# A hybrid decoder trunk on one core: the first eight convolution outputs in two halves of the contraction, and later outputs over more banks

### What is the reference?

```python
c_act = jax.nn.silu(c)
mod = c_act @ ada_w[i] + ada_b[i]                    # 6 x 1024 values a layer
sh1, sc1, g1, sh2, sc2, g2 = jnp.split(mod, 6, axis=-1)
h = rms_norm(x, tok_norm[i]) * (1 + sc1) + sh1       # needs sc1, sh1 alone
b_gate, c_gate, v = jnp.split(h @ w_in, 3, axis=-1)  # "conv_in": 3072 outputs
u = c_gate * v
y = (b_gate * causal_conv3(u)) @ w_out               # "conv_out"
x = x + g1 * y
h = rms_norm(x, ch_norm[i]) * (1 + sc2) + sh2
x = x + g2 * peer_mixer(h, ...)                      # most of the time
```

### What was edited?

- The ada rows are ordered so that the first eight hold scale and shift of the first four of eight input blocks, the next eight those of the other four.
- The first eight panels are loaded as eight half panels: a slot holds the first (later the second) half of the contraction for two outputs. TensorE multiplies the four first-half entries, then the four second-half entries, into eight half banks that stay open between.
- Normalisation is done in two halves, on ScalarE (high) and VectorE (low).
- The outputs from the ninth on take banks in turn (0, 1, 2, and some others at first), and each waits for a count of evacuations. The copy of the c gate goes from VectorE to ScalarE, into two buffers.
- In the load order, each group of three ada rows now follows a group of three panels; the panels of the group are the same as before, the ada rows stood before them.

```diff
+SPLIT = 4
+SPLIT_PAIRS = ((0, 1), (2, 4), (3, 5), (6, 7))
+CONV_BANK = {8: (0, 2), 9: (1, 5), 10: (2, 6), 11: (3, 8), 12: (0, 9), 13: (1, 10), 14: (2, 11)} | {
+    j: (j % 3, j - 2) for j in range(15, 24)}
...
-            for j in range(1, KB):
-                load_ada(j, KB + j, j % ADA)
-            for j in range(KB // 2):
-                load_ada(KB + j, j, (KB + j) % ADA)
-            for j in range(2):
-                load_panel("conv_in", j)
-            for j in range(KB // 2, KB):
-                load_ada(KB + j, j, (KB + j) % ADA)
-            for j in range(2, RAW):
-                load_panel("conv_in", j)
-            with sp.Fori(0, 2) as it:
-                for b in range(4):
-                    for j in range(3):
-                        load_ada(it * 12 + (16 + 3 * b + j), it * 12 + (16 + 3 * b + j), (16 + 3 * b + j) % ADA)
-                    for j in range(3):
-                        load_panel("conv_in", 3 * b + j + RAW, 12, it)
+            row_of = lambda n: (0 if n % 8 // 4 else KB) + n // 8 * 4 + n % 4
+            for n in range(2, KB):
+                load_ada(n, row_of(n), n % ADA)
+            for j, rows in enumerate(((), (8, 9), (10, 11), (12, 13, 14, 15))):
+                load_half(j, 0)
+                for n in rows:
+                    load_ada(n, row_of(n), n % ADA)
+            for b in range(8):
+                for j in range(3 * b, 3 * b + 3):
+                    if j < SPLIT:
+                        load_half(j, 1)
+                    else:
+                        load_panel("conv_in", RAW + j)
+                for n in range(16 + 3 * b, 19 + 3 * b):
+                    load_ada(n, n, n % ADA)
...
-            busy(PAN[0], 50)
-            first_pair(norm_hi, norm_ready, 0, lambda p: wait_panel("conv_in", p), fill=5)
-            for j in range(2, 24):
-                full_panel("conv_in", j)
+            busy(PAN[0], 20)
+            pe.wait_ge(rstd0_copied, 1)
+            half_weights_hi(0, 0)
+            half_weights_hi(1, 0)
+            half_weights_lo(0, 0)
+            half_weights_lo(1, 0)
+            for i in range(2, SPLIT):
+                half_weights_hi(i, 0)
+                half_weights_lo(i, 0)
+            busy(ps[4], 8)
+            for i in range(SPLIT):
+                half_weights_hi(i, 1)
+                half_weights_lo(i, 1)
+            for j in range(2 * SPLIT, 24):
+                pe.wait_ge(evac["conv_in"], CONV_BANK[j][1] + 2)
+                hi_then_lo(conv_product(j), "conv_in", j, norm_act)
...
                     if b:
                         ada_row(15 + 3 * b, 12, it, 3 * b - 1)
-                    wait_product("conv_in", 12 * it + 3 * b)
-                    dve.tensor_copy(c_sb, PAN[3 * b % 2][:, 0:T]).then_inc(evac["conv_in"], 1)
+                    n = 4 * it + b
                     ada_row(16 + 3 * b, 12, it, 3 * b)
                     dve.drain()
-                    wait_product("conv_in", 12 * it + 3 * b + 1)
-                    dve.tensor_tensor(u_pad[:, 2:2 + T], PAN[(3 * b + 1) % 2][:, 0:T], c_sb, ALU.mult
-                                      ).then_inc(evac["conv_in"], 1)
+                    wait_product("conv_in", conv_entry(3 * n + 1))
+                    dve.wait_ge(c_copied, n + 1)
+                    dve.tensor_tensor(u_pad[:, 2:2 + T], conv_product(3 * n + 1), c_sb[n % 2], ALU.mult
+                                      ).then_inc(evac["conv_in"], 2)
```

More of the change, by code:

```diff
@@ L47 @@
 HI_LEAD = HI - 1
+SPLIT = 4
+SPLIT_PAIRS = ((0, 1), (2, 4), (3, 5), (6, 7))
+SPLIT_PLACE = {j: (i, half) for i, pair in enumerate(SPLIT_PAIRS) for half, j in enumerate(pair)}
+CONV_BANK = {8: (0, 2), 9: (1, 5), 10: (2, 6), 11: (3, 8), 12: (0, 9), 13: (1, 10), 14: (2, 11)} | {
+    j: (j % 3, j - 2) for j in range(15, 24)}
+CONV_HIGH_AT = {11: 0, 13: 1, 16: 2, 18: 3}
 ADA = 6
@@ L110 @@
 MLA_ORDER = (3, 4, 5, 6, 0, 1, 2)
-PAIRS_IN_ORDER = ("conv_in", "conv_out", "sel0", "mla_in", "mla_out", "sel1")
+PAIRS_IN_ORDER = ("conv_out", "sel0", "mla_in", "mla_out", "sel1")
 QB_ORDER = (4, 5, 0, 1, 2, 3)
@@ L180, in program @@
         sq = arena[:, 0:2048]
-        c_sb = arena[:, 2048:2048 + T]
+        c_sb = [arena[:, a:a + T] for a in (2048, 2304)]
+        first_norm = arena[:, 4096:4096 + KB * T]
         conv_t = arena[:, 3072:3072 + T]
@@ L255, in program @@
         conv_sum = ps[7][:, T + 2:T + 14]
-        conv_ps = [ps[3 + k % 2][:, k % 4 // 2 * T:(k % 4 // 2 + 1) * T] for k in range(KB)]
+        conv_ps = [ps[4][:, k % 2 * T:(k % 2 + 1) * T] if k < KB // 2 else ps[3 + k % 2][:, k % 4 // 2 * T:(k % 4 // 2 + 1) * T]
+                   for k in range(KB)]
         sq_part = ps[4][:, 0:T]
@@ L291, in program @@
         gains0 = sem("first_gains_ready")
-        by_gain = sem("x_by_gain_ready")
+        c_copied = sem("c_gate_copied")
         x_ready = sem("x_ready")
@@ L380, in ring, with conv_product, conv_entry @@
             return i % RAW, i % LO, it * step + 16 * (i // RAW + 1), it * unroll + (i + 1)
+        def conv_product(j):
+            bank, half = SPLIT_PLACE[j] if j < 2 * SPLIT else (CONV_BANK[j][0], 0)
+            return ps[bank][:, half * T:(half + 1) * T]
+        def conv_entry(j):
+            return SPLIT + SPLIT_PLACE[j][0] if j < 2 * SPLIT else j
         @block.sync
@@ L393, in load_panel, with load_half @@
                 load(pan_in, it * unroll + (DENSE[stage] + j), stage, j, unroll, it, width)
+            def load_half(i, half):
+                slot, _, _, n = ring("conv_in", SPLIT * half + i)
+                first, second = SPLIT_PAIRS[i]
+                sp.wait_ge(lo_done, n)
+                sp.dma_start(raw[:, slot, :].rearrange("p (o n) -> p o n", o=2),
+                             pan_in[first:second + 1:second - first, :, half * D // 2:(half + 1) * D // 2].rearrange("o p n -> p o n")
+                             ).then_inc(landed[slot], 16)
             def load_ada(n, row, slot):
@@ L456, in _ @@
             load_ada(0, KB, 0)
+            load_ada(1, KB + 1, 1)
             sp.dma_start(xT[:], xT_in).then_inc(s_const, 16)
@@ L1009, in _, with half_products, half_weights_hi, half_weights_lo @@
             spread_rstd(1)
-            busy(PAN[0], 50)
-            first_pair(norm_hi, norm_ready, 0, lambda p: wait_panel("conv_in", p), fill=5)
-            for j in range(2, 24):
-                full_panel("conv_in", j)
+            busy(PAN[0], 20)
+            pe.wait_ge(rstd0_copied, 1)
+            def half_products(i, half, w, x):
+                slot = ring("conv_in", SPLIT * half + i)[w]
+                ready = ((norm_hi, norm_ready)[x]) if i == 0 and w == 0 else None
+                for k in range(KB // 2):
+                    if ready is not None:
+                        pe.wait_ge(ready, half * KB // 2 + k + 1)
+                    for o in range(2):
+                        c = (o * (KB // 2) + k) * P
+                        mm = pe.matmul(conv_product(SPLIT_PAIRS[i][o]), (w_hi, w_lo)[w][:, slot, c:c + P],
+                                       norm_act[x][half * KB // 2 + k],
+                                       start=(half + w + x + k + o == 0), stop=False,
+                                       skip_group_check=True)
+                return mm
+            def half_weights_hi(i, half):
+                pe.wait_ge(hi_done, ring("conv_in", SPLIT * half + i)[3])
+                half_products(i, half, 0, 0)
+                half_products(i, half, 0, 1)
+            def half_weights_lo(i, half):
+                pe.wait_ge(lo_done, ring("conv_in", SPLIT * half + i)[3] + RAW)
+                half_products(i, half, 1, 0).then_inc(pan_done, 1)
+            half_weights_hi(0, 0)
[12 more added lines that the diff above has]
+                hi_then_lo(conv_product(j), "conv_in", j, norm_act)
             conv_pair()
@@ L1053, in normalise @@
                 for k in range(KB):
-                    act.wait_ge(scaled, KB * (n - 1) + k + 1)
+                    act.wait_ge(scaled, KB * (n - 2) + k + 1)
                     c = l * 48 + s0 * KB + k
@@ L1247, in _, with first_normalise, copy_c_gate @@
             nc.scalar.copy(rstd[:, T:2 * T], STAT[:, T:2 * T]).then_inc(rstd0_copied, 1)
-            for j in range(2):
-                split_hi("conv_in", j)
[L1250 to L1263, removed]
+            def first_normalise(half):
+                act.wait_ge(gains0, half + 1)
+                act.wait_ge(by_rstd, half + 1)
+                for k in range(half * KB // 2, (half + 1) * KB // 2):
+                    nc.scalar.activation(act_hi[:, k * T:(k + 1) * T], act32[:, k * T:(k + 1) * T],
+                                         ACT.Identity, bias=mod[:, k:k + 1], scale=gain[:, k:k + 1]).then_inc(norm_hi, 1)
+            split_hi("conv_in", 0)
+            first_normalise(0)
+            for j in range(1, SPLIT + 1):
+                split_hi("conv_in", j)
+            first_normalise(1)
+            def copy_c_gate(b):
```

(53 more changed lines are left out.)

### What does the profiler show before the change?

How to read it: one execution, slowest core, us unless ns; L and a number is a source line. 1 busy time by engine, 2 the same in 40 slices (tenths; PEclk the granted TensorE clock), 3 DMA queues, 4 the chain that set the end, 5 groups by cost and what they waited for, 6 DMA issues and landing times.

```text
span 1878.6 us, 37381 instructions
## 1 busy us (share of the span) xinstructions
PE 1856.1 (99%) x12427; PEld 1646.2 (88%) x12427; DVE 1449.9 (77%) x2801; ACT 998.4 (53%) x1578; POOL 1034.2 (55%) x508
## 2 busy tenths in 40 slices
PE   8999999999999999999999999999999999999998
PEld 7999998888888888887789999988888888888887
DVE  6757998899878977797765489977886678666866
ACT  4354565555555555554465645555555555555553
POOL 3877557767776676100063575677787777771000
PEclk8999999999999999999998999999999999999999
DMA  8987657889888988787632576567787778777764
GB/s 345 362 270 252 209 135 185 231 225 247 236 235 231 278 229 242 245 282 233 228 112 85 173 243 191 137 157 183 184 204 184 192 189 219 189 190 213 228 191 140
DMA packets 222024, 399.45 MB, mean 213 GB/s; under 512 B 84192, under 2 KB 131680, under 8 KB 221536
## 3 DMA queue, kind: packets, MB, share of 16 engines
q1 hardware_dynamic: 137856, 383.21, 63.1%
q0 software_dynamic: 55296, 0.22, 7.3%
q10 hardware_dynamic: 28768, 14.68, 2.7%
HBM read 382.11 MB, written 15.93 MB: 212 GB/s over the span
## 4 chain that ended last, share of the span: by engine, by line
PE 93%; DVE 3%; DMA 1%; ACT 1%; issue 1%; POOL 0%; DVEq 0%; SPq 0%; ACTq 0%; POOLq 0%
PE bank L685 36%; PE bank L670 18%; PE bank L675 9%; PE bank L649 6%; PE bank L654 6%; PE bank L650 6%; PE bank L716 1%; PE bank L704 1%; PE bank L732 1%; PE bank L529 1%; DVE w_lo L1451 1%; PE bank L509 1%; DMA raw<-in_v_panels 1%; PE bank L511 1%; PE bank L510 1%
## 5 line engine op out<-in xcount | busy, mean ns | idle before, releaser
L1421 POOL DMA_INDIRECT gates_of_tile<-g_t,place x384 | 754.4, 1964 | 321.3 <-DMA gates_of_tile<-g_t,place 145.7
L1029 ACT CAST w_hi<-raw 128x1024 fp32r<-128x1024 f32 (+1 forms) x603 | 630.2, 1046 | 346.9 <-DMA raw<-in_v_panels 124.6
L1451 DVE TENSOR_TENSOR w_lo<-raw,w_hi 128x1024 fp32r<-128x1024 f32 x488 | 597.1, 1224 | 230.7 <-PE bank L685 107.4
L670 PE MATMUL bank<-act_two,w_hi 128*128 128x512 f32 x1536 | 379.3, 389 | 0.0
L1390 POOL TENSOR_TENSOR w_lo<-raw,w_hi 128x1024 fp32r<-128x1024 f32 (+2 forms) x115 | 272.8, 2376 | 145.5 <-PE bank L530 57.3
L670 PEld LDWEIGHTS bank<-act_two,w_hi 128*128 128x128 f32 x1536 | 288.3, 188 | 59.8
L685 PE MATMUL bank<-w_hi,wt_hi 128*128 128x512 f32 x1024 | 324.2, 397 | 3.7 <-DVE w_lo L1451 2.5
L685 PE MATMUL bank<-w_lo,wt_hi 128*128 128x512 f32 x1024 | 317.8, 391 | 0.0
L685 PE MATMUL bank<-w_hi,wt_lo 128*128 128x512 f32 x1024 | 317.0, 390 | 0.0
L649 PE MATMUL bank<-act_two,w_hi 128*128 128x256 f32 x984 | 246.3, 288 | 0.0
L650 PE MATMUL bank<-act_two,w_hi 128*128 128x256 f32 x984 | 241.2, 283 | 0.0
(11 more groups left out here) (260 smaller groups left out, 1908.9 us busy)
## 6 DMA issues: line engine op xcount, KB each, us to landing
raw<-in_u_panels SPq DMA_DIRECT2D x256, 512.0 KB
raw<-in_v_panels SPq DMA_DIRECT2D x256, 512.0 KB
raw<-in_panels SPq DMA_DIRECT2D x81, 512.0 KB
ada<-in_ada_rows SPq DMA_DIRECT2D x56, 512.0 KB
arena<-in_ada_rows SPq DMA_DIRECT2D x40, 512.0 KB, 6.8
gates_of_tile<-zero ACTq DMA_DIRECT2D x2, 4096.0 KB, 21.6
arena<-gates_of_tile SPq DMA_DIRECT2D x32, 256.0 KB
gates_of_tile<-g_t,place POOLq DMA_INDIRECT x384
```

The source lines that it names most:

```text
L670: pe.matmul(bank[:, 0:2 * T], w_hi[:, hi_slot, w], act_two[:, :, a], start=(k == 0), stop=False, skip_group_check=True)
L1029: nc.scalar.copy(w_hi[:, slot, 0:width], raw[:, slot, 0:width]).then_inc(hi_done, 1)
L1421: pool.indirect_dma_start(grid, bass.IndirectOffsetOnAxis(place[:, n:n + 1], 0), kept[:, n:n + 1], None, compute_op=ALU.add).then_inc(adde ...
L1451: dve.tensor_tensor(w_lo[:, lo_slot, 0:width], raw[:, slot, 0:width], w_hi[:, slot, 0:width].bitcast(F32), ALU.subtract).then_inc(lo_done, 1)
```

### How long did it take before?

| | |
|---|---|
| time, median of 3 runs (lowest to highest) | 1881.94 us (1876.82 to 1886.25) |
| span of the profiled execution | 1878.6 us |
| TensorE busy | 1856.1 us, 99% |
| VectorE, ScalarE, GpSimd busy | 77%, 53%, 55% |
| DMA, mean over the span | 213 GB/s |
| chain that ended last | TensorE 93%, VectorE 3%, DMA 1%, ScalarE 1% |

### What was expected?

It took TensorE, 99% busy, as the bound: a lead of about 11 us against some 19 us of waits, net about 8 us slower, plus a microsecond or two of low clock, gave 1891 us, range 1878 to 1903.

### What happened to the run time?

Change in run time: +1.2%.

The changed kernel takes 1902.64 us (median of 4 runs, 1898.47 to 1905.69) where the kernel before, in the runs it was compared with, takes 1879.38 us. The ratio is 1.0124, with a 95% interval of 1.0093 to 1.0156: slower by about 23 us.

What follows compares the result with a forecast made beforehand.

Steps and rivals of the forecast that it cites:

- The main cause: conv_in from output 15 on: ada rows behind their panels delay c by v, idling TensorE about 4.8 us per triple.
- its own terms: Conv_in triples, after the first product: row issued near 3.2 us, lands 5.5 to 6.6 us later, reduced in 1.22 us.
- four waits of 4.8 us: TensorE idle before outputs 15, 18, 21 and conv_out, about 4.8 us each, some 19 us with a smaller wait at 13.
- the smaller one before output 13: Conv_in, output 13: a smaller TensorE wait, counted within the some 19 us, with no size of its own.
- the way to the other side: Conv_in loads: emptier DMA queue lands rows some 3.5 us after issue, waits shrink to 2.5 us each; about 1877 us.
- A microsecond or two: TensorE's stretches with idle time: a lowered granted clock adds a microsecond or two to the time.
- the lead: Opening of conv_in: second halves at 37 us, eight outputs done at 48 us where before four were; about 11 us won.
- its starting point: Opening of the kernel before: TensorE waits for all sixteen ada rows, first useful multiplication at 32.55 us.

### Why was the prediction right in its sign and short in its size?

The forecast was 1891 us, slower by 9 us; 1902.6 us was measured, slower by 23 us and 0.4 us inside the upper end of the stated range (1903). Outputs are numbered from 0 here: output 8 is the ninth.

**The main cause, foreseen.** The prediction said that ada rows loaded behind their panels would leave VectorE without its row, the product of c and v without VectorE, and TensorE without a bank, once per triple from output 15 on and before conv_out. That happened: TensorE waits 2.73, 3.75 and 4.18 us before outputs 15, 18 and 21 and 3.39 us before conv_out. It is shown from both sides. The same order of loads put into the kernel before, with nothing else changed, costs 48 us (1926.1 us). And the changed kernel with only the last four groups of rows loaded ahead of their panels takes 1889.6 us; it ends conv_out 17.0 us earlier (138.97 against 155.94 us), 15.2 us of it won behind the ninth output, where the moved loads act. The new banks, their counted waits and the c gate's copy on ScalarE are all in this last kernel, and it has no wait before outputs 18 and 21 and conv_out. None of them is in the kernel before with its loads reordered, and it waits in every triple. So they are not what causes these waits.

**Sizes of that step.** The prediction had the product of c and v 10.6 to 11 us after the first product of a triple, with rows landing 5.5 to 6.6 us after issue; its own terms (3.2, 5.5 to 6.6 and 1.22 us) add up to 9.9 to 11.0. Output 15 ended near 90.3 us and the product of c and v at 99.7 us, 9.4 us later; the row was read 4.6 us after issue (93.22 to 97.82), and 5.0 us after it in the triple of output 18. So the prediction's four waits of 4.8 us (19 us) came out as 14.1 us, and the smaller one before output 13 as 1.0 us. The emptier queue that it named as the way to the other side did shorten the waits, but not to 2.5 us each.

**The clock, under-sized.** "A microsecond or two" was about 6 us. Outputs 15, 18 and 21 start at 85.64, 99.78 and 114.35 us, the ones behind them at 90.11, 104.25 and 119.64 us: 4.5, 4.5 and 5.3 us for what takes 2.9 us at the full clock, and output 22 took 0.4 us more. Waits and clock together, 15.1 + 6.0 us, account for all but about 1 us of the 21.9 us by which the changed kernel fell further behind between its ninth output (61.34 us) and conv_out (129.37 us). Behind the wait before conv_out the granted clock fell once more, to 0.50 from 131 to 134 us, and conv_out took 1.7 us longer than before. The Trainium skill, page "TensorE: Matmul & The Clock Gate", section "HAM oscillation — how this bites in real kernels", tells of kernels in which waits for data bring the clock down again and again; the trace agrees, with four falls behind idle times of 2.7 to 4.2 us.

**The step that failed: the lead.** The prediction put the second halves at 37 us and eight outputs done at 48 us, 11 us ahead. They began at 45.8 us and were done at 61.3 us, 1.9 us behind the kernel before. This is the largest error, 13 us. The waits, some 4 us shorter in all than forecast, hid part of it, and the low clock added some 4 us beyond what was forecast. That the total was still inside the range is partly luck, for the error of the lead and that of the waits work against each other. The sign did not need that: waits and clock (21.1 us) are more than the lead that was forecast.

The prediction has no term for VectorE's own work on the first half, and its starting point was misread: it took TensorE to wait for all sixteen ada rows until 32.55 us, while in the trace the sixteenth is read at 32.74 us, and ScalarE, busy with all eight blocks from 28.57 us, was what ended last. VectorE is not free: in its fixed order the normalisation of the first half stands before rows eight to fifteen. The chain in the changed kernel is this:

- The sums of squares ended at 18.96 us, not 14.48 as before: x landed 1.2 us later behind a second ada row, TensorE's clock fell while it was idle for 2.60 us, and 32 multiplications took 6.96 us in place of 3.70. The granted clock of 10 to 20 us was 0.57, against 0.83 before.
- The four normalised blocks took 7.56 us on VectorE where some 1.7 us would be an estimate for undisturbed work (0.4 us each, as they take with an operand in PSUM), because GpSimd worked beside them. Formed with an operand in PSUM they took 1.66 us, but then the four subtractions behind them rose from 1.43 to 6.26 us.
- VectorE turned to the next eight rows at 32.70 us. It never waited for one: six had long been issued, the last two could go out only when it had freed their slots, and it read all eight back to back, the last starting at 41.45 us. DMA meanwhile moved 142 GB/s from 30 to 40 us where it had moved 380 in the kernel before: its slots were full.
- The second half of the blocks followed from 43.15 us, and TensorE waited for it until 49.44 us. VectorE had no idle time from 23.72 us to then.

The row of the windows that shows both, the changed kernel from 30 to 40 us (busy time of each engine, TensorE's granted clock, DMA share, GB/s):

```profile
30.00:40.00 10.00, 8.17 (x55) 8.17 (x56) 9.76 (x19) 1.05 (x1) 3.23 (x3) 0.83 0.46 142
```

VectorE is busy 9.76 of 10 us and the DMA under half. In the kernel before the DMA share of the same stretch was 0.96; in the changed kernel this stretch is bound by VectorE. The trace fits the Trainium skill, page "SBUF — State Buffer", section "Who interferes with whom", which says that VectorE's two-port modes (which tensor_scalar can enter) and its instructions with two SBUF inputs take turns with GpSimd over one pair of ports, a whole instruction at a time. The evidence here is the instruction that sped up when one operand moved to PSUM, and the one behind it that slowed.

Putting x first and taking the blocks off the shared port, on top of the late rows ahead, won another 5 us (1884.4 us); how much of it is each edit and how much is scatter of the clock in the sums is not shown. The kernel is still 0.38% slower than before. Of the 25.5 us at the end of conv_out, the order of the late loads is 15.2 us, 1.8 us is scatter of the opening, and 3.9 us more went with the two edits. The remaining 4.6 us hide a lead: in this last kernel the ninth output starts at 55.90 us, 3.6 us ahead of the kernel before (59.48 us), and then waits of 0.99, 0.40 and 4.43 us and the low clock behind them take it away. The longest, before output 15, comes from the order of loads that was used there, in which six rows in a row delay a panel. So the split gave a lead of 3.6 us in this execution, about a third of the forecast 11. Whether an order of loads without these waits, and a VectorE that reads rows before it normalises, would beat the kernel before was not tried.

### What carries over to other kernels?

Where one queue loads for two consumers, the place of a load in it sets when its reader can start: count, from the event that lets the load out, the landing, the reader and what the reader's engine does next, and hold that against the work that the bottleneck has left in its buffers; then check the other side, for a load put too early blocks what stands behind it until its slot is free. When an opening is cut in two to start earlier, cost every engine that now does half a stage between two others, not only the one that was waiting. Price the low clock too: in this kernel 10.7 us of waits, of 2.7 to 4.2 us each, were followed by 6.0 us of loss at the low clock.

### What did the runs show of the hardware that was not expected?

- Four tensor_scalar of 128x256 float32, SBUF to SBUF, took 7.5 us beside GpSimd's tensor_tensor of 2.4 us each; four instructions of the same size with one operand in PSUM took 1.66 us beside the same GpSimd work.
- Thirty-two multiplications of one column, in one profiled execution each of eight kernels, took 3.70 us in two (idle before them 1.43 and 1.50 us), 4.08 us in one (idle 0.21 us) and 5.56 to 6.96 us in five (idle 1.54, 1.09, 1.98, 2.19 and 2.60 us, from the quickest to the slowest). The idle time alone doesn't tell. The clock fell in every one, between 11 and 15 us: where the sums took 3.70 us it fell only at their end (1.00 until 14 us, in both), and where they took 6.96 us it fell before they began (0.68 from 11 to 12 us). Three kernels with the same opening differ by 0.7 us (6.25 to 6.96 us).
- The first of a group of three ada rows was read 4.6 us after its issue where TensorE stalled (93.22 to 97.82), against 6.6 us in the kernel before, where it ran through (94.62 to 101.21).
